# Hybrid encoder layer on eight cores: last query quarter in two chunks, K of heads 2 and 3 inside attention, later pieces for the first quarter

## The chip, the cores and the metric

One Trainium2 chip, all 8 of its cores. Each core computes two of the 16 sequences, one after the other, with the same program; no data goes between cores. The metric is device time in microseconds (us) of the slowest core.

## The reference, cut to what matters

```
h = x + W_o[ rms_norm(gelu(g) * RG-LRU(conv(u))) ++ rms_norm(attention(q, k, v)) ]     # mixer, on rms_norm(x)
h = h + W_down( silu(conv(g')) * conv(val) )                                            # ConvGLU, on rms_norm(h)
out = rms_norm(h)

attention: 8 heads, q and k of 96 (64 + 32 rotated, the rotated part of k shared by all heads), v of 64,
           2048 queries x 2048 keys, both directions, softmax over all keys
```

The model width is 1024, a sequence has 2048 tokens, the feed-forward width is 2816.

## The kernel before

Every engine has its own hand-written list of work in one block, and semaphores (the `Sig` objects: `tick` counts one, `at` is the value to wait for) join the lists. An engine works its list strictly in order, so a wait holds up all that stands behind it. The tokens of a sequence are 16 blocks of 128. Per sequence the stages are: projections and RG-LRU, attention with the output projection beside it, a short tail, the up projection with its convolution (22 steps `j`), the down projection.

**Attention.** The queries are cut into four quarters of 512. Work goes quarter by quarter, head by head, so there are 32 iterations `it` of 16 key blocks, in 256 groups `g` of two key blocks. For a group TensorE makes two score products of 512 columns (`score(g)`, L742) into one of two pairs of PSUM banks, ScalarE takes exp of 128x1024 in one instruction (L1131, tile `PT`), and TensorE multiplies by V in 8 products of 65 columns (L787, `PVM`). `score(g + 2)` waits for the exp of group g. VectorE divides by the sum after each iteration (`pv_scale`, signal `YM`).

**Pieces beside attention.** `beside(s, g)` in the list of TensorE places other products behind the group's own: K of later heads (`later_k_mm`, groups in the table `K_AT`), queries of later blocks (`later_q_mm`, blocks 4 to 8 in `Q_AT`, a half of 384 columns x 2 products in each of two groups, then one block per 16 groups), the sums of squares of the LRU output (`group_mm` in four groups from `STAT_AT`), and the output projection, one product of 512 columns (`o_step`, L721) per group from group 72 on. A block's projection is two halves of 8 products. `group_mm` part 0 waits for the squares of the LRU output (`SQL`, GpSimd) and for `JHD(7, 0)`, the products of query block 7 that VectorE reads from the same PSUM bank.

**A later query block** goes through four engines. TensorE makes its product, VectorE multiplies by cos and sin and copies (`later_q_half`, L1457 to L1459, signal `JHD`), GpSimd adds (`rope_later_q`, L1826 and L1827), and the queue of SyncE issues a DMA transpose into `QT` (`transpose_q`, L439). There is one staging tile `qsl`, so `later_q_half` of block b waits until the transpose of block b - 1 has landed (`QTD`). The list of GpSimd here is: rope of block 4, four squares of `yTl` (L1837), rope of block 5, two squares, the eight loads of the output weights (`load_w_o`, L1802, f32 in DRAM to bf16), rope of block 6, of block 7, and so on.

**Prologue.** TensorE makes K of heads 0 to 3 (`k_mm`, units u = 0 to 7 of two heads x 512 keys), transposes query blocks 0 to 3, and makes V of the 16 key blocks (`v_mm`). ScalarE copies K (L1122, L1124; of units 6 and 7 VectorE copies one head) and the transposed queries (L1116); VectorE copies V (L1420).

**Tail.** What is left of the output projection after the last group (half of block 11 and blocks 12 to 15), each block's norm (square, GpSimd for the power, VectorE to multiply), transposes by TensorE of the attention output (`y_transpose`, L797) and of the normed h (`h_transpose`, L807) and ScalarE's copies of them, with four of the eight tiles of up step 0 (`first_up`, L828) between. The rest of the up projection starts when block 15 is copied (`HNT(15)`).

Of the kernel before, what the change touches and what calls it, by code (L numbers as in the profile page):

```python
# [74 lines left out]
def emit_program(seen):  # L75
# [84 lines left out]
    PT = [sb(f"PT{i}", R + 181248 + 2048 * i, BF16, [2, 512]) for i in range(4)]  # L160
# [6 lines left out]
    NUNIT = 8 * 4 * NB  # L167
    NG = NUNIT // 2
# [217 lines left out]
    K_BANK = (1, 3, 5, 1, 3, 2, 5, 4)  # L386
# [10 lines left out]
    with nc.psum_tensor("ps", [128, 8, 512], F32) as PS, nc.Block() as block:  # L397
# [9 lines left out]
        def _(e):  # L407
# [44 lines left out]
            def attention(s):  # L452
# [12 lines left out]
                for blk in range(12):  # L465
# [9 lines left out]
                    if blk >= 1:  # L475
                        load_residual(s, blk + 3)
                store_h1(s, 11)
                load_residual(s, 15)
# [59 lines left out]
        def _(e):  # L538
# [115 lines left out]
            def fill(n):  # L654
                for _ in range(n):
                    e.matmul(bank(1), w_ukv_b[:, 0:128], ckvT[:, 0:512], start=True, stop=True)
# [11 lines left out]
            def k_mm(s, u):  # L668
                if u == 0:
                    e.wait_ge(*SCN.at(s, 3, 0, 1))  # L670
                if u < 3:
                    e.wait_ge(*QNP.at(s, u, 1))
                elif u == 5 or u == 7:
                    e.wait_ge(*QTE.at(s, (u - 3) // 2))
                else:
                    e.wait_ge(*KEA.at(s, {3: 0, 4: 1, 6: 2}[u]))
# [15 lines left out]
            def later_q_mm(s, blk, half):  # L692
                if blk in (4, 5, 6):
                    e.wait_ge(*KEV.at(s, {4: 8, 5: 12, 6: 14}[blk] + half))
# [9 lines left out]

            def o_step(s, blk, n, k):
                if k == 0:
                    if blk == 0 and n == 0:
                        e.wait_ge(*WO.at(s, 7))
                    if n == 0 and blk + 9 < NB:
                        e.wait_ge(*JHD.at(s, blk + 9, 0))  # L710
                    elif n == 1 and blk + 9 < NB:
                        e.wait_ge(*JHD.at(s, blk + 9, 1))
                    else:
                        e.wait_ge(*H1.at(s, blk - 1, n))
                if k == 4 and n == 0:
                    if blk < 12:
# [4 lines left out]
                i = e.matmul(bank(6 + n), y, w_o_b[k // 4][:, k % 4, n * 512:(n + 1) * 512], start=k == 0, stop=k == 7)  # L721
# [3 lines left out]
            def o_half(s, blk, n):  # L725
                for k in range(8):
                    o_step(s, blk, n, k)

            def score(s, g):
                if g >= 2:  # L730
                    e.wait_ge(*EXPD.at(s, g - 2))
                for a in range(2 * g, 2 * g + 2):
                    it, kb = a // NB, a % NB
                    h, qq = it % 8, it // 8
                    if kb == 0 and h == 0 and qq > 0:
                        for b in range(4):
                            e.wait_ge(*QTD[b].at(s, 4 * qq + b))
                    if kb == 0 and it == 4:
                        e.wait_ge(*KPED[1].at(s, 7))
                    if kb % 4 == 0 and it in (4, 6):  # L740
                        e.wait_ge(*KEV.at(s, it * 2 + kb // 4))
                    i = e.matmul(bank(2 * (g % 2) + a % 2), kt(h)[0:96, tk(kb)], QT[qq % 2][0:96, h, :], start=True, stop=True)  # L742
                i.then_inc(*SMM.tick(s, g))
# [11 lines left out]
            def beside(s, g):  # L755
# [9 lines left out]
                if p >= 5 and t < 8:  # L765
# [6 lines left out]
                if p >= 4 and t >= 8:  # L772
                    o_step(s, p - 4, 0, t - 8)

            def attention(s, g):
                if g > 0 and g + 2 < NG:
                    score(s, g + 2)
                e.wait_ge(*EXPD.at(s, g))
                for a in range(2 * g, 2 * g + 2):
# [1282 lines left out]
```

## Time and profile before

| what | value |
|---|---|
| median of 3 runs | 1936.66 us (1935.89 to 1937.24) |
| the profiled execution, its time | 1938.03 us |
| span of the slowest core (core 1) in it | 1936.5 us; the other cores 1923.4 to 1934.7 us |
| TensorE busy | 1739.2 us, 90% |
| ScalarE busy | 1236.8 us, 64% |
| VectorE busy | 1249.1 us, 65% |
| exp of attention (L1131) | 512 of 1021 ns each, ScalarE idle 34.6 us ahead of them |
| mean granted TensorE clock, core 1 | 0.955 of full speed |

Times in rows count from the first instruction of the span. The profiled execution is 1.4 us above the median, so a difference found in the trace is taken off the median as it is. "Busy" is an average over stages with different limits; what an edit is worth is read in its own stage.

### The profile page before, as it was taken

To read this page: it belongs to the slowest core of one execution; us is meant where nothing else is said; L and a number is where in the kernel's file an instruction comes from. 1 tells how busy PE (TensorE), PEld (TensorE's weight loads), DVE (VectorE), ACT (ScalarE), POOL (GpSimd) and SP (SyncE) were. 2 spreads that over 40 slices of the span, in tenths; PEclk is the share of its full clock that TensorE was granted. 3 is DMA by queue.
4 is the path that set the end of the run, shared out by engine and by line. 5 is a ranking of instruction groups with operands and counts; after the bars stand their busy time and mean duration, and the time that the engine had idled before them with its cause. 6 is when DMAs were issued, how large, how long until landed. Compare 5 with 4: busy or idle time off the path is not lost.

```text
span 1936.5 us, 33512 instructions; the slowest of 8 cores (1923.4 to 1936.5 us)
## 1 busy us (share of the span) xinstructions
PE 1739.2 (90%) x11656; PEld 849.2 (44%) x11656; DVE 1249.1 (65%) x1437; ACT 1236.8 (64%) x1407; POOL 362.4 (19%) x632
## 2 busy tenths in 40 slices
PE   5676688999999999999997666899999999999998
PEld 2322245555444444444553223555554444444443
DVE  3779852453478888954546997244446898987322
ACT  4599988999754444423546998999994444443111
POOL 4600131122211111102440003311121111110000
PEclk8888798999999999999999778999999999999999
DMA  9300052444535454527542002424463545452332
GB/s 243 47 1 0 22 99 45 96 105 102 138 55 66 50 66 49 66 57 221 175 110 68 1 22 64 69 70 112 106 121 82 65 50 65 50 64 51 112 115 101
DMA packets 196915, 155.00 MB, mean 80 GB/s; under 512 B 159504, under 2 KB 166416, under 8 KB 196752
## 3 DMA queue, kind: packets, MB, share of 16 engines
q0 software_dynamic: 109728, 47.07, 20.3%
q1 hardware_dynamic: 87024, 105.79, 19.1%
q8 instruction: 99, 1.62, 0.4%
q14 instruction: 64, 0.52, 0.1%
HBM read 149.02 MB, written 33.55 MB: 94 GB/s over the span
## 4 chain that ended last, share of the span: by engine, by line
PE 78%; ACT 10%; issue 5%; DVE 3%; DMA 3%; POOL 1%; SPq 0%; ACTq 0%; DVEq 0%; POOLq 0%
PE ps L828 31%; PE ps L844 16%; PE ps L742 11%; PE ps L787 5%; PE ps L721 5%; PE ps L604 2%; ACT PT L1131 2%; DMA QT<-qsl 2%; PE ps L561 2%; PE ps L592 2%; PE ps L627 1%; ACT ra L1084 1%; ACT a L1106 1%; PE ps L702 1%; DMA w_in_t<-w_in 1%
## 5 line engine op out<-in xcount | busy, mean ns | idle before, releaser
L828 PE MATMUL ps<-hnT,wupb 128*128 128x512 bf16 x2816 | 614.3, 381 | 2.7 <-ACT hnT L1156 2.7
L1131 ACT ACTIVATE PT<-ps 128x1024 bf16<-128x1024 f32 x512 | 493.9, 1021 | 34.6 <-PE ps L742 20.7
L828 PEld LDWEIGHTS ps<-hnT,wupb 128*128 128x128 bf16 x2816 | 276.5, 98 | 337.6 <-issue 9.7
L1165 ACT ACTIVATE acc<-ps,CST 128x1024 f32<-128x1024 f32 x176 | 211.3, 1200 | 249.6 <-PE ps L828 249.6
L742 PE MATMUL ps<-QT,KT 96*128 96x512 bf16 x1024 | 308.0, 382 | 17.6 <-ACT PT L1131 11.7
L1519 DVE SCALAR_TENSOR_TENSOR acc<-ps,CST,acc 128x1023 f32<-128x1023 f32 (+1 forms) x176 | 225.2, 1280 | 49.2 <-ACT acc L1165 44.8
L787 PEld LDWEIGHTS ps<-VA,PT 128*128 128x128 bf16 x4096 | 193.5, 97 | 128.4 <-issue 10.1
L1523 DVE SCALAR_TENSOR_TENSOR acc<-ps,CST,acc 128x1023 f32<-128x1023 f32 (+1 forms) x176 | 225.8, 1283 | 18.7 <-DVE acc L1519 0.5
L787 PE MATMUL ps<-VA,PT 128*128 128x65 bf16 x4096 | 209.1, 193 | 2.9 <-DVE VA L1420 2.1
L1210 ACT ACTIVATE ysq<-yo 128x1024 bf16<-128x1024 f32 x32 | 33.8, 1056 | 205.4 <-DVE yo L1543 205.4
L1856 POOL DMA_DIRECT2D wupb<-w_up x88 | 78.1, 894 | 464.3 <-PE ps L828 416.0
L844 PE MATMUL ps<-wdbA,actT 128*128 128x512 bf16 x704 | 160.1, 379 | 0.0
L844 PE MATMUL ps<-wdbB,actT 128*128 128x512 bf16 x576 | 134.8, 379 | 0.0
L1543 DVE TENSOR_TENSOR yo<-ps,hr 128x512 f32<-128x512 f32 x64 | 43.5, 689 | 125.9 <-PE ps L844 119.5
L1173 ACT ACTIVATE sgl<-acc 128x2048 f32<-128x2048 f32 x44 | 84.1, 1911 | 59.4 <-DVE acc L1523 59.4
L627 PE MATMUL ps<-xcb,gate_b 128*128 128x512 bf16 x112 | 44.9, 519 | 80.1 <-DVE xcb L1366 44.7
L742 PEld LDWEIGHTS ps<-QT,KT 96*128 96x128 bf16 x1024 | 71.5, 97 | 101.1 <-issue 70.1
L1532 DVE TENSOR_TENSOR actT<-sgl,acc 128x2048 bf16<-128x2048 f32 x44 | 100.9, 2292 | 5.5 <-DVE acc L1523 1.2
L844 PEld LDWEIGHTS ps<-wdbA,actT 128*128 128x128 bf16 x704 | 68.2, 98 | 79.0
L1440 DVE RECIPROCAL SMALL<-ps 128x4 f32<-128x4 f32 x64 | 11.6, 182 | 138.1 <-PE ps L787 137.9
L721 PE MATMUL ps<-w_o_b,yTb 128*128 128x512 bf16 x256 | 88.1, 378 | 3.7 <-ACT yTb L1144 3.7
L1548 DVE SCALAR_TENSOR_TENSOR yo<-yo,STATS,BC 128x1024 f32<-128x1024 f32 x32 | 41.1, 1285 | 75.5 <-POOL STATS L1849 75.5
(188 smaller groups left out, 2115.2 us busy)
## 6 DMA issues: line engine op xcount, KB each, us to landing
wupb<-w_up POOLq DMA_DIRECT2D x88, 256.0 KB, 5.0
xt<-x SPq DMA_DIRECT2D x32, 512.0 KB, 8.4
h1t<-x SPq DMA_DIRECT2D x32, 512.0 KB, 3.9
out<-h1t SPq DMA_DIRECT2D x32, 512.0 KB, 2.7
hr<-out SPq DMA_DIRECT2D x32, 512.0 KB, 4.3
out<-yo SPq DMA_DIRECT2D x32, 512.0 KB, 2.9
wdbA<-w_down POOLq DMA_DIRECT2D x22, 256.0 KB, 6.1
wdbB<-w_down POOLq DMA_DIRECT2D x18, 256.0 KB, 5.7
```

The source lines that it names most:

```text
L721: i = e.matmul(bank(6 + n), y, w_o_b[k // 4][:, k % 4, n * 512:(n + 1) * 512], start=k == 0, stop=k == 7)
L742: i = e.matmul(bank(2 * (g % 2) + a % 2), kt(h)[0:96, tk(kb)], QT[qq % 2][0:96, h, :], start=True, stop=True)
L787: i = e.matmul(bank(4 + it % 2)[:, qb * 66:qb * 66 + 65], PT[g % 4][:, a % 2, qb * 128:(qb + 1) * 128], VA[:, kb * 8 + it % 8, 0:65], star ...
L828: i = e.matmul(bank(part * 4 + t), wupb[j % 2][:, k, part * 128:(part + 1) * 128], hnT[:, t, k, :], start=k == 0, stop=k == 7)
L844: i = e.matmul(bank(2 * pair + n), actT[:, NB - 1 - k, j, :], w, start=j == 0, stop=j == NJ - 1)
L1131: e.activation(out=PT[g % 4][:, :, :], in_=PS[:, 2 * (g % 2):2 * (g % 2) + 2, :], func=AF.Exp).then_inc(*EXPD.tick(s, g))
L1165: i = e.activation(out=acc[part][:, hf * HT:(hf + 1) * HT].rearrange("p (a b) -> p a b", a=2), in_=PS[:, part * 4 + hf * 2:part * 4 + hf * ...
L1173: e.activation(out=sgl[:, :], in_=acc[0][:, :], func=AF.Silu).then_inc(*SIL.tick(s, j))
L1519: e.scalar_tensor_tensor(out=a[:, f0:hi], in0=u[:, f0 - 1:hi - 1], scalar=CST[:, C_FW + jj * 3:C_FW + jj * 3 + 1], in1=a[:, f0:hi], op0=AL ...
L1523: e.scalar_tensor_tensor(out=a[:, f2:hi - 1], in0=u[:, f2 + 1:hi], scalar=CST[:, C_FW + jj * 3 + 2:C_FW + jj * 3 + 3], in1=a[:, f2:hi - 1] ...
L1532: e.tensor_tensor(out=actT[:, :, j, :], in0=sgl[:, :].rearrange("p (b t) -> p b t", b=NB), in1=acc[1][:, :].rearrange("p (b t) -> p b t", ...
L1856: e.dma_start(out=wupb[j % 2][:, :, part * 128:(part + 1) * 128], in_=w_up_v[:, :, col:col + 128]).then_inc(*WUP[j % 2].tick(s, j, part))
```

## The change

It does four things. (1) K of heads 2 and 3 (units 4 to 7) moves from the prologue into groups 3, 4, 7 and 8 of attention, and VectorE alone copies it; two filler products stand between the V products, and the first groups of attention stand between the last V products. (2) The K units of later heads and the query blocks 4 to 8 stand in other groups (`K_AT`, `Q_AT`), and the sums of squares start at group 52 and not 44. (3) The last query quarter is done as two chunks of 256 queries: 16 iterations of 4 groups, a group being four key blocks x 256 queries, so the exp keeps its 128x1024. Blocks 12 and 13 are complete halfway through the quarter. (4) From group 200 on 80 `o_step` products lie in 56 groups (blocks 8 to 12), and blocks 13 to 15 come behind attention; up step 0's four tiles come behind all of the output projection.

```
-    K_AT = {1: 8, 2: 9, 8: 10, 9: 11, 12: 12, 13: 13, 21: 14, 22: 15}
-    Q_AT = {4: 4, 17: 5, 30: 6, 41: 7, 54: 8}
-    STAT_AT = 44
-    LASTD = 10
+    K_AT = {3: 4, 4: 5, 7: 6, 8: 7, 10: 8, 11: 9, 19: 10, 20: 11, 22: 12, 23: 13, 26: 14, 27: 15}
+    Q_AT = {30: 4, 36: 5, 42: 6, 48: 7, 58: 8}
+    STAT_AT = 52
+    LASTD = 11
+    def group(g):
+        if g < 192:
+            return g // 8, [(g % 8 * 2 + i) for i in range(2)], 4
+        return 24 + (g - 192) // 4, [((g - 192) % 4 * 4 + i) for i in range(4)], 2
...
             def score(s, g):
+                w = nq * 128
+                col = blk % 4 * 128
+                for i, kb in enumerate(kbs):
+                    ps = PS[:, 2 * (g % 2) + i * w // 512, i * w % 512:i * w % 512 + w]
+                    m = e.matmul(ps, kt(h)[0:96, tk(kb)], QT[blk // 4 % 2][0:96, h, col:col + w], start=True, stop=True)
...
             def beside(s, g):
-                if p >= 5 and t < 8:
+                if g < 200 and p >= 5 and t < 8:
                     o_step(s, p - 5, 1, t)
...
+                if g >= 200:
+                    for i in range((g - 200) * 80 // 56, (g - 199) * 80 // 56):
+                        o_step(s, 8 + i // 16, i // 8 % 2, i % 8)
...
-                o_half(s, 11, 1)
-                first_up(s, 0, 0)
-                y_transpose(s, 12)
-                o_half(s, 12, 0)
...
+                o_part(s, 13, 0, 0, 8)
+                o_part(s, 13, 1, 0, 8)
+                y_transpose(s, 14)
+                o_part(s, 14, 0, 0, 4)
+                o_part(s, 14, 1, 0, 4)
+                y_transpose(s, 15)
+                o_part(s, 14, 0, 4, 8)
+                o_part(s, 14, 1, 4, 8)
...
+                h_transpose(s, 12)
                 first_up(s, 0, 0)
-                y_transpose(s, 12)
+                h_transpose(s, 13)
```

**TensorE around the first sum of squares.** `IG,sqL` is `group_mm`, `w_uq_b,cqT` a half of a later query block, `QT,KT` scores and `VA,PT` the products with V. Before, groups 42 to 44:

```order
L702 MATMUL ps<-w_uq_b,cqT 128x384 [waits later_q_products]
L702 MATMUL ps<-w_uq_b,cqT 128x384
L742 MATMUL ps<-QT_133,KT_136 128x512 [waits p_done]
L742 MATMUL ps<-QT_133,KT_136 128x512
L787 MATMUL ps<-VA,PT_157 128x65 [waits p_done]
L787 MATMUL ps<-VA,PT_157 128x65 x7
L742 MATMUL ps<-QT_133,KT_136 128x512 [waits p_done]
L742 MATMUL ps<-QT_133,KT_136 128x512
L787 MATMUL ps<-VA,PT_154 128x65 [waits p_done]
L787 MATMUL ps<-VA,PT_154 128x65 x7
L751 MATMUL ps<-IG_48,sqL 128x1 [waits yl_squared,later_q_products]
L751 MATMUL ps<-IG_48,sqL 128x1 x15
```

Of the change, groups 51 and 52:

```order
L780 MATMUL ps<-QT_133,KT_136 128x512 [waits p_done]
L780 MATMUL ps<-QT_133,KT_136 128x512
L829 MATMUL ps<-VA,PT_157 128x65 [waits p_done]
L829 MATMUL ps<-VA,PT_157 128x65 x7
L780 MATMUL ps<-QT_133,KT_136 128x512 [waits p_done,kT_by_dve]
L780 MATMUL ps<-QT_133,KT_136 128x512
L829 MATMUL ps<-VA,PT_154 128x65 [waits p_done]
L829 MATMUL ps<-VA,PT_154 128x65 x7
L789 MATMUL ps<-IG_48,sqL 128x1 [waits yl_squared,later_q_products]
L789 MATMUL ps<-IG_48,sqL 128x1 x15
```

The first product of the sums stands eight groups later and still waits for the products of query block 7.

**TensorE behind attention.** `IDENT,yn` is a transpose of the attention output, `IDENT,hn` one of the normed h, `hnT,wupb` an up tile. Before, from the last product with V on:

```order
L721 MATMUL ps<-w_o_b_51,yTb_165 128x512
L721 MATMUL ps<-w_o_b_50,yTl 128x512 [waits h1_done]
L721 MATMUL ps<-w_o_b_50,yTl 128x512 x3
L721 MATMUL ps<-w_o_b_51,yTb_165 128x512 x4
L828 MATMUL ps<-hnT,wupb_177 128x512 [waits w_up_in0,hnT_in0,hnT_in1]
L828 MATMUL ps<-hnT,wupb_177 128x512 x7
L797 MATMUL ps<-IDENT,yn_160 128x128 [waits y_attn_normal]
L797 MATMUL ps<-IDENT,yn_160 128x128 x3
L721 MATMUL ps<-w_o_b_50,yTl 128x512 [waits h1_done]
L721 MATMUL ps<-w_o_b_50,yTl 128x512 x3
L721 MATMUL ps<-w_o_b_51,yTb_162 128x512 [waits y_attn_T_done]
L721 MATMUL ps<-w_o_b_51,yTb_162 128x512 x3
```

Of the change:

```order
L756 MATMUL ps<-w_o_b_51,yTb_162 128x512 x2
L756 MATMUL ps<-w_o_b_50,yTl 128x512 [waits h1_done]
L756 MATMUL ps<-w_o_b_50,yTl 128x512 x3
L756 MATMUL ps<-w_o_b_51,yTb_163 128x512 [waits yT_in1]
L756 MATMUL ps<-w_o_b_51,yTb_163 128x512 x3
L756 MATMUL ps<-w_o_b_50,yTl 128x512 [waits h1_done]
L756 MATMUL ps<-w_o_b_50,yTl 128x512 x3
L756 MATMUL ps<-w_o_b_51,yTb_163 128x512 x4
L841 MATMUL ps<-IDENT,yn_160 128x128 [waits y_attn_normal,ym_done]
L841 MATMUL ps<-IDENT,yn_160 128x128 x3
```

Behind the last group there is now a whole block (13) whose attention half was transposed by DMA during attention, ahead of the first transpose that needs the last iteration.

## Rows read from the trace of the kernel before

**Rows 1.** Busy time by windows, L1131 alone, last quarter; window, length, busy (count), clock, DMA

```profile
447.20:507.60 60.40, 60.23 (x63) 1.00 0.55 113
```

**Rows 2.** The chain that ended last, one group with half a query block; start, us

```profile
332.50 0.32 PE ps L702 x2
332.82 0.22 PE ps L721
333.04 0.43 PE ps L742 x2
333.47 0.24 PE ps L787 x8
```

**Rows 3.** Timeline of ScalarE, core 1, a run that ends with half a query block

```profile
342.48 6.76 ACT L1131 ACTIVATE PT<-ps 128x1024 bf16<-128x1024 f32 x7 [0.19 <-PE ps L787]
```

**Rows 4.** Timeline of ScalarE, core 1, first sequence; start, duration, count, [idle before <-releaser]

```profile
241.70 1.94 ACT L1131 ACTIVATE PT<-ps 128x1024 bf16<-128x1024 f32 x2 [0.46 <-PE ps L742]
...
299.94 1.02 ACT L1131 ACTIVATE PT<-ps 128x1024 bf16<-128x1024 f32 x1 [3.37 <-PE ps L742]
...
307.69 11.69 ACT L1131 ACTIVATE PT<-ps 128x1024 bf16<-128x1024 f32 x12 [0.27 <-PE ps L742]
319.93 10.59 ACT L1131 ACTIVATE PT<-ps 128x1024 bf16<-128x1024 f32 x11 [0.55 <-PE ps L787]
```

**Rows 5.** Timeline of ScalarE, core 1, second sequence

```profile
1183.53 1.94 ACT L1131 ACTIVATE PT<-ps 128x1024 bf16<-128x1024 f32 x2 [0.46 <-PE ps L742]
...
1255.44 13.50 ACT L1131 ACTIVATE PT<-ps 128x1024 bf16<-128x1024 f32 x14 [0.40 <-PE ps L787]
```

**Rows 6.** Timelines of GpSimd, VectorE and TensorE, core 1, first sequence

```profile
257.48 0.46 POOL L1826 TENSOR_TENSOR qsl<-qu,qu 128x128 bf16<-128x128 f32 x1 [20.54 <-DVE qsl L1459]
...
258.31 7.45 POOL L1837 TENSOR_TENSOR sqL<-yTl 128x1024 bf16<-128x1024 bf16 x4
...
274.58 3.74 POOL L1837 TENSOR_TENSOR sqL<-yTl 128x1024 bf16<-128x1024 bf16 x2
278.26 4.34 POOL L1802 DMA_DIRECT2D w_o_b<-w_o  x8
...
297.38 0.29 DVE L1457 TENSOR_TENSOR qu<-ps,CST 128x128 f32<-128x128 f32 x1 [5.75 <-DMA QT<-qsl]
...
298.35 0.56 PE L751 MATMUL ps<-IG,sqL 128*128 128x1 bf16 x16 [2.71 <-DVE qsl L1459]
```

**Rows 7.** Timelines of GpSimd and VectorE, core 4, first sequence

```profile
273.17 4.34 POOL L1802 DMA_DIRECT2D w_o_b<-w_o  x8
...
289.59 0.29 DVE L1457 TENSOR_TENSOR qu<-ps,CST 128x128 f32<-128x128 f32 x1 [1.63 <-DMA QT<-qsl]
```

**Rows 8.** The tile QT, core 1, 240 to 520 us: issue to landing of its 12 transposes

```profile
DMA to landing us min/median/max: 3.0/3.1/11.8
```

**Rows 9.** Busy time by windows, core 1; length, PE, PEld, DVE, ACT, POOL, clock, DMA, GB/s

```profile
302.00:304.00 2.00, 2.00 (x41) 1.45 (x39) 0.00 (x0) 1.30 (x2) 0.00 (x0) 0.50 0.30 55
```

**Rows 10.** Timeline of TensorE, core 1, from the last group to the up projection

```profile
508.79 0.40 PE L787 MATMUL ps<-VA,PT 128*128 128x65 bf16 x8 [0.38 <-ACT PT L1131]
...
541.78 3.57 PE L828 MATMUL ps<-hnT,wupb 128*128 128x512 bf16 x8 [1.35 <-ACT hnT L1156]
```

**Rows 11.** The chain that ended last, tail of the first sequence

```profile
527.34 1.73 PE ps L721 x8
...
529.29 1.73 PE ps L828 x8
...
532.75 0.45 PE ps L807 x8
```

**Rows 12.** Timelines of ScalarE and TensorE, core 1, end of the prologue

```profile
239.28 0.58 ACT L1122 CAST KT<-ps 64x512 bf16<-64x512 f32 x1
...
241.01 0.59 PE L742 MATMUL ps<-QT,KT 96*128 96x512 bf16 x2 [0.54 <-ACT QT L1116]
```

**Rows 13.** Part 5 of the page: weight loads of the scores; busy us, mean ns

```profile
L742 PEld LDWEIGHTS ps<-QT,KT 96*128 96x128 bf16 x1024 | 71.5, 97 | 101.1 <-issue 70.1
```

More of the change, by code:

```diff
@@ L159, in emit_program @@
     GST = sb("GST", R + 40448, F32, [8, NB])
-    PT = [sb(f"PT{i}", R + 181248 + 2048 * i, BF16, [2, 512]) for i in range(4)]
+    PT = [sb(f"PT{i}", R + 181248 + 2048 * i, BF16, [1024]) for i in range(4)]
     yq = [sb(f"yq{i}", R + 73728 + 8192 * i, F32, [4, 512]) for i in range(2)]
@@ L464, in attention @@
                     transpose_q(s, blk)
-                for blk in range(12):
+                for blk in range(8):
                     if blk % 4 == 0:
@@ L720, in o_step, with o_part @@
                 y = yTl[:, k, tk(blk)] if k < 4 else yTb[blk % 4][:, k - 4, :]
-                i = e.matmul(bank(6 + n), y, w_o_b[k // 4][:, k % 4, n * 512:(n + 1) * 512], start=k == 0, stop=k == 7)
+                i = e.matmul(bank(o_bank(blk, n)), y, w_o_b[k // 4][:, k % 4, n * 512:(n + 1) * 512], start=k == 0, stop=k == 7)
                 if k == 7:
                     i.then_inc(*OMM.tick(s, blk, n))
-            def o_half(s, blk, n):
-                for k in range(8):
+            def o_part(s, blk, n, first, last):
+                for k in range(first, last):
                     o_step(s, blk, n, k)
             def score(s, g):
+                it, kbs, nq = group(g)
+                h, blk = it % 8, first_block(it)
                 if g >= 2:
                     e.wait_ge(*EXPD.at(s, g - 2))
[L732 to L743, printed above, removed]
+                if g == first_group(it) and h == 0 and it > 0:
+                    for b in range(blk, blk + nq):
+                        e.wait_ge(*QTD[b % 4].at(s, b))
+                if g == first_group(4):
+                    e.wait_ge(*KPED[1].at(s, 7))
+                if it in (2, 4, 6) and kbs[0] % 4 == 0:
+                    e.wait_ge(*KEV.at(s, it * 2 + kbs[0] // 4))
+                w = nq * 128
[3 more added lines that the diff above has]
+                    m = e.matmul(ps, kt(h)[0:96, tk(kb)], QT[blk // 4 % 2][0:96, h, col:col + w], start=True, stop=True)
+                m.then_inc(*SMM.tick(s, g))
             def group_mm(s, part):
@@ L944, in _ @@
-                for g in range(NG):
+                    if v in (11, 13):
+                        attention(s, (v - 11) // 2)
+                for g in range(2, NG):
                     attention(s, g)
-                o_half(s, 11, 1)
+                o_part(s, 13, 0, 0, 8)
[5 more added lines that the diff above has]
+                o_part(s, 14, 0, 4, 8)
@@ L1699, in _ @@
                         h_square(s, blk - 1)
[L1700 removed]
+                    if blk % 4 != 3:
                         y_square_attn(s, blk + 1)
@@ new lines, in _ @@
+                pv_scale(s, 24)
+                y_square_attn(s, 9)
+                h1_half(s, 7, 1)
+                y_normalize_attn(s, 9)
+                h_square(s, 7)
+                pv_scale(s, 25)
+                h1_normalize(s, 7)
+                pv_scale(s, 26)
+                h1_half(s, 8, 0)
+                y_square_attn(s, 10)
+                pv_scale(s, 27)
+                y_normalize_attn(s, 10)
+                h1_half(s, 8, 1)
+                h_square(s, 8)
+                pv_scale(s, 28)
@@ L1936, in _ @@
                 rope_later_q(s, 8)
-                for blk in range(12):
+                for blk in range(8):
                     if blk % 4 == 0:
```

347 lines of the change are left out of this document (192 added, 155 removed).

## The prediction, written before the changed kernel ran

> **What bounds the kernel now.** I read the page first, then the timeline of ScalarE in attention, then GpSimd, VectorE and TensorE where ScalarE has gaps, and last the chain that ended last. Each of the two sequences has about 267 us of attention. Where nothing is late, ScalarE sets the pace there: 63 exps in 60.4 us, 0.959 us each [rows 1]. TensorE needs 0.43 + 0.24 + 0.22 = 0.89 us for a group with one product of the output projection [rows 2], so it is less than a tenth faster, and it has no store of work ahead: a group that also carries half a query block (0.32 us) takes 1.21 us, and ScalarE then stands 0.19 us and loses the 0.06 us by which its exps otherwise overlap, 0.25 in all [rows 3]. What TensorE takes above 0.96 in a group is lost.
>
> The first quarter is far off this pace. The first exp starts at 241.70 and exp 64 at 319.93, 78.2 us for 64 [rows 4]; in the second sequence it is 71.9 [rows 5]; at 0.96 it would be 61.4. Part is the prologue's end. The rest is one wait: TensorE stands at its first sum of squares until VectorE has made query block 7, and VectorE waits for the DMA transpose of block 6 [rows 6]. That transpose flies beside the loads of the output weights and landed only 19.1 us after their first issue (278.26 to 297.38 [rows 6]; on core 4 it was 16.4 [rows 7]), where a transpose alone takes 3.1 [rows 8]. After the stop TensorE ran at 1.2 GHz (granted clock 0.50 [rows 9]) for some 9 us: five exps take 7.75 us, from 299.94 to 307.69, and not 4.8 [rows 4].
>
> Behind the last group the tail takes 541.78 - 508.79 = 33.0 us until the up projection runs freely [rows 10]. Its eight products of the projection take 1.73, an up tile 1.73 and a transpose of h 0.45 [rows 11]. It holds 72 products of the projection (15.6), 4 tiles (6.9), 5 transposes of h (2.3), 4 small ones (0.9) and the last V products (0.4): 26.1, so some 7 us are idle.
>
> **1, the prologue.** The first scores wait for the copy of query block 3 [rows 12]. Five copies of K, 0.58 each [rows 12], leave ScalarE ahead of it: 2.9 us, exp 0 at 238.8. The K work is not saved but put behind the last V on VectorE, which is not late with it: unit 4 is wanted at group 14 and would be ready near group 3 to 5. The first groups stand between the last V products, for which I allow 2.5 us. Exp 31 then starts at 238.8 + 31 x 0.97 + 2.5 = 271.4.
>
> **2, the first quarter.** Query block 4 now comes in groups 30 and 31, not 4 and 5. Each step behind it follows from the order of the lists. Its second half is ready on VectorE 2.7 us after exp 31 starts (an estimate: exp 1.02, V products 0.24, the half 0.32, VectorE's three operations and the hops), 274.1. GpSimd does the rope (0.83), four squares (7.45), the rope of block 5 (0.83) and two squares (3.7) [rows 6]: 12.9, so the first weight load goes out at 287.1 and not 278.3. Block 6 has its rope behind the eight issues (4.34), and its transpose starts near 292.4, again in the middle of those loads. I take 18.5 us from the first load to the landing, nearer to core 1 (19.1) than to core 4 (16.4), as core 1 is the slowest. So block 6 lands at 305.6.
>
> TensorE meanwhile reaches the sums at group 52: exp 52 would start at 271.4 + 21 x 0.97 = 291.8, so it stands there from about 293.1. It goes on 0.97 us after VectorE does (298.35 against 297.38 [rows 6]), at 306.6: a stop of 13.5 us. ScalarE has exps 53 and 54 ready and is then out of work as well. Exp 55 starts 1.6 us after TensorE resumes, 308.2, and exp 64 nine later: five of them took 7.75 at the low clock, four take 3.9, and half a query block at 1.2 GHz adds some 0.5: 320.3. Before it was 319.93. In the first sequence the edit so gives nothing (+0.4). The second starts 941.83 later, so exp 64 comes at 1262.1 against 1255.44 [rows 5]: +6.7, as before the stop there was small. Sum **+7.1**. With 16.4 for the loads it is +2.9, with 19.1 it is +8.3.
>
> **3, the last quarter.** 80 products lie in 56 groups, so 24 groups have two. A double group costs 0.67 + 0.43 = 1.11 of TensorE, 0.15 above the pace; by [rows 3] all of it is lost, apart from a little that single groups let it catch up. I take 0.14, 24 x 0.14 = 3.3 us per sequence. Lower bound: the mean load, 0.67 + 0.216 x 80/56 = 0.98, 0.02 above the pace, 56 times, 1.2. Upper: every second product in full, 24 x 0.216 = 5.2. Scores of 256 columns have no row. 512 columns take 0.215, 384 take 0.16 and the 65 of V 0.03, weight load included [rows 2], so time goes with the columns and four times 256 should cost what two times 512 do. Their bound above is 0.03 for each of two more products, 64 x 0.06 = 3.8. The divisions double in number on VectorE, which is not the limit. Sum **+6.6**.
>
> **4, the tail.** 2 products of block 12 and 48 of blocks 13 to 15 (10.8), 4 tiles (6.9), 4 transposes of h (1.8), 2 small (0.4), the last V products (0.4), the last copy with its hops (1.35 [rows 10]) are 21.7. Block 13 covers the square, power and multiplication of block 14 but for about 0.6, and the normed block 14 comes about 0.5 late for its transpose, as ScalarE must first copy block 12: 22.7. That is 10.3 less than 33.0, **-20.6** for two sequences. If the idle 7 us stayed, it would be 5.2 each (24 products).
>
> **The sum:** 7.1 + 6.6 - 20.6 = -6.9 us. The profiled 1938.0 becomes 1931.1, the median 1936.7 becomes 1929.8.
>
> **The rivals.** *Short stop.* Block 6 lands soon, since its transpose starts when the loads are less than a third done or because fewer cores load at once. With the 3.1 us of a transpose alone [rows 8] TensorE would go on near 296.5, the clock might hold, and exp 64 would come about 13.5 us sooner in each sequence: -34, 1903. Halfway it is 1915. For it speaks only the median of [rows 8]; against it, that both rows beside the loads ended far later. The Trainium skill (DMA: Bandwidth & Descriptors, Queues, rings and completion order) says that a DMA engine takes turns between its queues packet by packet; by that the transpose would not stand behind all loads, and the time would lie on this rival's side. The landings of 16.4 and 19.1 us show how little that helped.
>
> *TensorE is the limit of the last quarter.* It loses the upper 5.2 us or a little more: +3.8 or more to the sum, 1933.6 to 1937, no difference. For it: no slack is seen in [rows 3].
>
> *Weight loads come out* (slower). 256-column scores need two more weight loads per group, 256 in all, each busy 97 ns [rows 13]. If those were bare, +24.8 us: 1954.6. It decides from 42 ns of a load on, where -6.9 becomes +3.9. Against it: eight V products with their eight loads fit in 0.24 us [rows 2]. The Trainium skill (TensorE: Matmul & The Clock Gate, Back-to-back issue gap) has the load share the spacing, about 81 ns for a pair of 128 columns; by that eight V products would take 0.65 us and every group would be bound by TensorE. Here a V product takes 30 ns, so the trace does not agree.
>
> *Nothing changes* because the waits only move is part of the second rival.
>
> **How the numbers follow.** Forecast 0.48, short stop 0.15, TensorE-bound last quarter 0.22, bare weight loads or a still longer landing 0.15. 0.2% is 3.9 us, about what this measurement can tell from no change: faster below 1932.8, slower above 1940.5. The forecast's own range is 1924 to 1935 (loads 16.4 to 19.1, last quarter 1.2 to 5.2), four fifths of it faster. Faster: 0.39 + 0.15, with a little of the second rival 0.55; slower 0.16; the rest 0.29. The range of 8 in 10 reaches into the short stop and past the second rival: 1906 to 1943.
>
> **What would show it.** Exp 0 about 2.9 us sooner. TensorE idle 10 to 14 us ahead of L789 in both sequences, released by VectorE, that by the landing of `QT`; granted clock 0.5 behind it. In the last 56 groups exps 1.0 us apart on average. From the last V products to the free up projection 23 us. The forecast is wrong if the stop is short or absent, if a product of the projection waits in the last quarter for a transposed block or `h1_done`, or if the tail stays above 27 us.

## The result and the profile after

The changed kernel takes 1932.08 us (median of 9 runs, 1929.53 to 1934.35) against 1937.24 (median of 9 runs of before). The ratio is 0.9963, with a 95% interval of 0.995 to 0.9977: 7.2 us faster, between 4.5 and 9.7. Here and below a ratio is one of means (the two medians are 5.2 us apart), and every run's time and ratio leaves out its executions in a slower state that the chip falls into with any kernel. The forecast was 1929.8, a change of -6.9. The profiled execution took 1931.11 us, its slowest core is now core 3 (span 1929.5), and all rows of after are of core 3 unless another is named.

A sum that lands this close says little, for it is made of a large gain and two losses. So the steps are looked at one by one. First ScalarE in the first quarter, sequence 1 and then sequence 2 (start, duration, count, idle before and who ended it); these answer to [rows 4, 5]:

```profile
241.94 1.02 ACT L1161 ACTIVATE PT<-ps 128x1024 bf16<-128x1024 f32 x1 [3.23 <-PE ps L780]
243.67 1.02 ACT L1161 ACTIVATE PT<-ps 128x1024 bf16<-128x1024 f32 x1 [0.71 <-PE ps L780]
...
248.51 50.38 ACT L1161 ACTIVATE PT<-ps 128x1024 bf16<-128x1024 f32 x51 [0.52 <-PE ps L780]
311.76 1.02 ACT L1161 ACTIVATE PT<-ps 128x1024 bf16<-128x1024 f32 x1 [12.87 <-PE ps L780]
...
324.33 11.59 ACT L1161 ACTIVATE PT<-ps 128x1024 bf16<-128x1024 f32 x12 [0.83 <-PE ps L829]
```

```profile
1174.88 1.02 ACT L1161 ACTIVATE PT<-ps 128x1024 bf16<-128x1024 f32 x1 [0.94 <-PE ps L780]
...
1246.48 1.02 ACT L1161 ACTIVATE PT<-ps 128x1024 bf16<-128x1024 f32 x1 [14.21 <-PE ps L780]
...
1258.87 6.76 ACT L1161 ACTIVATE PT<-ps 128x1024 bf16<-128x1024 f32 x7 [0.40 <-PE ps L780]
```

Exps 4 to 54 run in one piece, 51 in 50.38 us, and then ScalarE is idle for 12.87 us (14.21 in sequence 2). From exp 0 to exp 64 it is 324.33 - 241.94 = 82.4 us and 1258.87 - 1174.88 = 84.0 (exps 55 to 63 lie between the second and the third row of sequence 2). Each of the 8 cores has this stop in both sequences, 9.5 to 14.3 us. Before, no core waited there longer than the 3.37 us of [rows 4], and three cores less than 1.

Who makes it stop is seen on GpSimd, VectorE and TensorE, as in [rows 6]:

```profile
278.40 0.46 POOL L1894 TENSOR_TENSOR qsl<-qu,qu 128x128 bf16<-128x128 f32 x1 [40.65 <-DVE qsl L1474]
...
279.23 7.44 POOL L1905 TENSOR_TENSOR sqL<-yTl 128x1024 bf16<-128x1024 bf16 x4
...
287.45 3.74 POOL L1905 TENSOR_TENSOR sqL<-yTl 128x1024 bf16<-128x1024 bf16 x2
291.14 4.34 POOL L1870 DMA_DIRECT2D w_o_b<-w_o  x8
...
309.20 0.29 DVE L1472 TENSOR_TENSOR qu<-ps,CST 128x128 f32<-128x128 f32 x1 [15.67 <-DMA QT<-qsl]
...
310.17 0.56 PE L789 MATMUL ps<-IG,sqL 128*128 128x1 bf16 x16 [12.21 <-DVE qsl L1474]
```

The eight loads from issue to landing (the tile w_o_b):

```profile
DMA to landing us min/median/max: 5.2/10.1/13.7
```

The rope of block 4 comes first in GpSimd's list and is not ready before group 31; it sat idle 40.65 us for it. Before, that rope came 20.9 us sooner; now the squares and weight loads stand waiting behind it, and the first load goes out 12.9 us later than before (291.14 against 278.26). The transpose of block 6 then flies beside the loads, VectorE waits 15.67 us for it, TensorE 12.21 for VectorE. The first sums run at a granted clock of 0.50 again, as in [rows 9] (windows: length, PE, PEld, DVE, ACT, POOL, clock, DMA share, GB/s):

```profile
311.00:319.00 8.00, 8.00 (x100) 5.11 (x99) 1.19 (x6) 4.88 (x5) 3.23 (x3) 0.50 0.18 35
```

The prologue is best read from ScalarE's table load to its first exp, here on core 1:

```profile
224.53 1.28 ACT L1098 ACT_TABLE_LOAD   x1
...
235.83 1.02 ACT L1161 ACTIVATE PT<-ps 128x1024 bf16<-128x1024 f32 x1 [1.39 <-PE ps L780]
```

11.3 us; before it was 13.7 on the same core (the table load started at 227.98, exp 0 at the 241.70 of [rows 4]).

The last quarter, ScalarE's exps alone in the window from exp 192 to the start of exp 255, answers to [rows 1]:

```profile
436.60:499.50 62.90, 61.19 (x64) 1.00 0.57 121
```

63 exps in 62.9 us and not in 60.4. The tail answers to [rows 10]; below it, from the same timeline, one group with four scores of 256 columns:

```profile
515.11 0.40 PE L829 MATMUL ps<-VA,PT 128*128 128x65 bf16 x8 [0.20 <-ACT PT L1161]
...
519.51 0.38 PE L841 MATMUL ps<-IDENT,yn 128*128 128x128 bf16 x4
...
526.90 0.61 PE L851 MATMUL ps<-IDENT,hn 128*128 128x128 bf16 x8
...
538.21 7.07 PE L874 MATMUL ps<-hnT,wupb 128*128 128x512 bf16 x32 [1.35 <-ACT hnT L1184]
```

```profile
513.17 0.60 PE L780 MATMUL ps<-QT,KT 96*128 96x256 bf16 x4
513.61 0.41 PE L829 MATMUL ps<-VA,PT 128*128 128x65 bf16 x8
```

The tail is 538.21 - 515.11 = 23.1 us and was 33.0. The four scores take 513.61 - 513.17 = 0.44 us; two of 512 took 0.43 [rows 2].

The gain goes on behind the point where this tail ends. Before, TensorE stood idle for 2.67 us ahead of the last transposes of h and for 1.35 more ahead of the free up projection, and its first 16 products there took 6.0 us at a mean granted clock of 0.57. Of the change, only the 1.35 are left so close to it, and the 16 products take 3.5 us at 1.00. Before (core 1) the wait and a window with 17 products, then a window of after (core 3), also with 17:

```profile
539.76 0.66 PE L807 MATMUL ps<-IDENT,hn 128*128 128x128 bf16 x8 [2.67 <-DVE hn L1507]
```

```profile
541.80:547.80 6.00, 6.00 (x17) 2.19 (x18) 3.54 (x3) 2.04 (x2) 0.00 (x0) 0.57 0.13 50
```

```profile
538.20:541.70 3.50, 3.49 (x17) 1.61 (x18) 2.42 (x2) 2.08 (x2) 0.00 (x0) 1.00 0.02 5
```

It is so on every core and in both sequences: 4.8 to 6.2 us before, 3.4 to 3.5 in after. On the two slowest cores that is 4.9 us less for both sequences together.

In part 5 of the page the exps' idle time grew, from 34.6 us before:

```profile
L1161 ACT ACTIVATE PT<-ps 128x1024 bf16<-128x1024 f32 x512 | 496.7, 1022 | 55.2 <-PE ps L780 47.9
```

ScalarE waits 20.6 us more and the kernel is still faster: the tail lies behind the last exp, and this row doesn't count it.

### The profile page after: what moved, and what is told of

The parts are those of the page before. It is cut to its first block, busy times and chain, and to the rows that moved or that the text cites. A ratio compares the mean times of both kernels' runs of the same rounds, so it can differ in the third digit from the quotient of the medians.

```text
span 1929.5 us, 34110 instructions; the slowest of 8 cores (1917.4 to 1929.5 us)
## 1 busy us (share of the span) xinstructions
PE 1730.6 (90%) x11898; PEld 876.2 (45%) x11898; DVE 1267.6 (66%) x1493; ACT 1222.5 (63%) x1377; POOL 355.9 (18%) x632
## 3 DMA queue, kind: packets, MB, share of 16 engines
q0 software_dynamic: 109728, 47.07, 20.6%
## 4 chain that ended last, share of the span: by engine, by line
PE 70%; ACT 16%; issue 6%; DVE 3%; DMA 3%; POOL 2%; ACTq 0%; DVEq 0%; POOLq 0%; SPq 0%
PE ps L874 31%; PE ps L890 16%; ACT PT L1161 9%; PE ps L780 7%; PE ps L756 4%; PE ps L829 3%; PE ps L639 2%; PE ps L627 2%; PE ps L596 1%; PE ps L662 1%; DMA QT<-qsl 1%; DMA w_in_f<-w_in 1%; POOL sqL L1905 1%; ACT ra L1115 1%; ACT a L1137 1%
## 5 line engine op out<-in xcount | busy, mean ns | idle before, releaser
L780 PE MATMUL ps<-QT,KT 96*128 96x512 bf16 (+1 forms) x1280 | 309.8, 339 | 16.1 <-ACT PT L1161 11.3
L1238 ACT ACTIVATE ysq<-yo 128x1024 bf16<-128x1024 f32 x32 | 33.8, 1056 | 206.4 <-DVE yo L1558 206.4
L780 PEld LDWEIGHTS ps<-QT,KT 96*128 96x128 bf16 x1280 | 101.7, 97 | 100.0 <-issue 65.0
L890 PEld LDWEIGHTS ps<-wdbB,actT 128*128 128x128 bf16 x576 | 56.4, 98 | 67.9
L756 PE MATMUL ps<-w_o_b,yTb 128*128 128x512 bf16 x256 | 87.1, 379 | 0.0
```

What stands on the lines that cost most here:

```text
L756: i = e.matmul(bank(o_bank(blk, n)), y, w_o_b[k // 4][:, k % 4, n * 512:(n + 1) * 512], start=k == 0, stop=k == 7)
L780: m = e.matmul(ps, kt(h)[0:96, tk(kb)], QT[blk // 4 % 2][0:96, h, col:col + w], start=True, stop=True)
L890: i = e.matmul(bank(2 * pair + n), actT[:, NB - 1 - k, j, :], w, start=j == 0, stop=j == NJ - 1)
```

## The experiments

All ratios are to the kernel before, from runs on the same chip. First two that take the change apart.

**old_quarter**: constants, K and Q pieces and prologue of before, last quarter and tail of after.

```diff
-    K_AT = {3: 4, 4: 5, 7: 6, 8: 7, 10: 8, 11: 9, 19: 10, 20: 11, 22: 12, 23: 13, 26: 14, 27: 15}
-    Q_AT = {30: 4, 36: 5, 42: 6, 48: 7, 58: 8}
-    STAT_AT = 52
+    K_AT = {1: 8, 2: 9, 8: 10, 9: 11, 12: 12, 13: 13, 21: 14, 22: 15}
+    Q_AT = {4: 4, 17: 5, 30: 6, 41: 7, 54: 8}
+    STAT_AT = 44
```

> The changed kernel with its prologue and first quarter put back as before (pieces of K of heads 2 and 3 in the prologue by both engines, old places of the K and Q pieces and of the sums of squares), the last quarter in chunks and the tail as changed. By the measured parts (tail 9.8 less per sequence, last quarter 2.4 more) it takes 1922 us (1919 to 1926): 7 to 10 us less than the changed kernel. If the parts are not additive, because the slower last quarter or the tail only pays for the cores that the first quarter left late, it lies within 3 us of 1932.

Measured: 1922.7 us, ratio 0.9908 (0.9884 to 0.9933), 17.8 us less than before. The tail is as short as in after, 532.90 - 509.84 = 23.1:

```profile
509.84 0.40 PE L832 MATMUL ps<-VA,PT 128*128 128x65 bf16 x8 [0.20 <-ACT PT L1178]
...
532.90 3.40 PE L877 MATMUL ps<-hnT,wupb 128*128 128x512 bf16 x15 [1.35 <-ACT hnT L1201]
```

**quarter_only**: the kernel before with the new constants, prologue and first quarter alone (the same lines the other way round).

> The kernel before with only the new prologue and first quarter; last quarter and tail as before. By the parts it is slower than before by 7 to 9 us: 1943 to 1947. If the gain of the prologue outweighs the stop on the slowest core it lies within 2 us of 1937; if the stop costs its whole 12 us in each sequence with nothing gained ahead of it, 1960.

Measured: 1950.26 us, ratio 1.0051 (1.0034 to 1.0068), 9.9 us more than before, where 7 to 9 were expected (1943 to 1947). It has the same stop (core 3):

```profile
310.09 1.02 ACT L1114 ACTIVATE PT<-ps 128x1024 bf16<-128x1024 f32 x1 [13.22 <-PE ps L738]
```

1.0051 x 0.9908 = 0.9959, and the whole change has 0.9963: the halves add up. More than half of what last quarter and tail give together is lost in the first quarter. The next runs ask by what.

**wo_late**: the changed kernel with the weight loads behind the rope of block 7, and **wo_first**: all squares and all loads ahead of the rope of block 4. GpSimd's list, first in wo_late and then in wo_first:

```diff
                 yl_squares(s, 3, 0)
                 yl_squares(s, 3, 1)
-                load_w_o(s)
                 rope_later_q(s, 6)
                 rope_later_q(s, 7)
+                load_w_o(s)
```

```diff
-                rope_later_q(s, 4)
                 for c in range(1, 3):
                     yl_squares(s, c, 0)
                     yl_squares(s, c, 1)
-                rope_later_q(s, 5)
                 e.wait_ge(*YL.at(s, 3))
                 yl_squares(s, 3, 0)
                 yl_squares(s, 3, 1)
                 load_w_o(s)
+                rope_later_q(s, 4)
+                rope_later_q(s, 5)
                 rope_later_q(s, 6)
```

> The changed kernel with only the w_o loads moved, behind the rope of block 7; the squares of yTl stay between the ropes. Theory of the collision (transposes that share the queues with w_o take 10 to 12 us instead of 3): no transpose of blocks 4 to 7 meets a load, the jump before exp 56 falls to 0 to 3 us, and what is new is a wait of the first o product (group 72) for w_o, 0 to 6 us; time 1905 to 1916. Theory of the squares (it is the 11 us of squares on GpSimd between ropes 4, 5 and 6 that are late): the jump stays at 8 us or more and the time at 1928 or above.

> The changed kernel with one edit in GpSimd's list: all squares of yTl and the eight w_o loads stand ahead of the rope of query block 4; nothing else moves. Main theory: the stop of 9.6 to 14.4 us before exp 56 comes from the place of the w_o loads (issued right ahead of the transposes of blocks 6 and 7) and from the squares between ropes 4 and 5. With both out of the way exp 64 comes 68 to 74 us after exp 0 instead of 80 to 84, so 8 to 13 us less per sequence and a time of 1905 to 1914 us against 1932.1. Rival A (the chain of transposes of blocks 4 to 7 is too long at any place of the loads): the jump stays over 8 us and the time within 3 us of 1932. Rival B (the loads now collide with block 4's transpose instead, so the stop is only moved): a jump of 3 to 6 us stays, and the time is 1912 to 1920.

**wo_late**, measured: 1909.2 us, ratio 0.9836 (0.9814 to 0.9858), from moving one line. The squares stayed where they were, and the stop is gone, so the loads made it. Exp 64 comes 66.9 to 67.2 us behind exp 0 in sequence 1 on seven cores. That no transpose of blocks 4 to 7 meets a load did not hold: block 7's is issued 0.24 us behind the first load. On core 5 it lands after 6.5 us and exp 64 isn't late, on core 0 after 15.6 and exp 64 waits 8.7 us. ScalarE, VectorE and TensorE of core 5:

```profile
244.15 59.54 ACT L1161 ACTIVATE PT<-ps 128x1024 bf16<-128x1024 f32 x60 [0.52 <-PE ps L780]
304.52 10.59 ACT L1161 ACTIVATE PT<-ps 128x1024 bf16<-128x1024 f32 x11 [0.83 <-PE ps L829]
317.66 1.02 ACT L1161 ACTIVATE PT<-ps 128x1024 bf16<-128x1024 f32 x1 [2.55 <-PE ps L780]
...
315.26 0.29 DVE L1472 TENSOR_TENSOR qu<-ps,CST 128x128 f32<-128x128 f32 x1 [6.45 <-DMA QT<-qsl]
...
316.22 0.43 PE L756 MATMUL ps<-w_o_b,yTl 128*128 128x512 bf16 x1 [2.05 <-DVE qsl L1474]
```

The wait at exp 75 that was expected is there (2.55 us), but not for what was expected. The product stands at L756 for query block 9 on VectorE, and that for the landing of a transpose, 6.45 us: now block 8's flies beside the loads. In sequence 2 exp 55 waits 0.8 to 2.0 us, which was expected of the squares, and exp 64 comes 68.9 to 72.3 us behind exp 0.

**wo_first**, measured: 1917.16 us, ratio 0.9877 (0.9858 to 0.9896). Its rival B holds: the collision moved to the transpose of block 4, and ScalarE stands at exp 45 for 3.7 to 7.5 us in sequence 1 (3 to 6 were expected) and for 1.4 to 5.6 in sequence 2. Core 1:

```profile
270.20 2.12 POOL L1870 DMA_DIRECT2D w_o_b<-w_o  x4 [5.76 <-PE ps L720]
...
288.47 0.29 DVE L1472 TENSOR_TENSOR qu<-ps,CST 128x128 f32<-128x128 f32 x1 [13.17 <-DMA QT<-qsl]
...
289.44 0.80 PE L732 MATMUL ps<-w_uq_b,cqT 128*128 128x384 bf16 x2 [5.12 <-DVE qsl L1474]
...
291.24 1.02 ACT L1161 ACTIVATE PT<-ps 128x1024 bf16<-128x1024 f32 x1 [5.99 <-PE ps L780]
```

The last four loads go out at 270.2, when unit 15 of K frees their buffer. The transpose that follows is issued at 275.9 and lands at 288.3, 18.1 us behind the issue of the first of them.

**split_wo** parts the loads around the transposes: squares and four loads ahead of the rope of block 4, four behind that of block 7. Against the list of wo_first:

```diff
-                load_w_o(s)
+                load_w_o(s, 0, 4)
                 rope_later_q(s, 4)
                 rope_later_q(s, 5)
                 rope_later_q(s, 6)
                 rope_later_q(s, 7)
+                load_w_o(s, 4, 8)
```

> The changed kernel with GpSimd's list in another order: all squares of yTl and four of the eight w_o loads ahead of the rope of block 4, the other four loads behind the rope of block 7. If the small waits left when all loads are late (0.9 to 2.6 us at exp 75, where the first o product waits for w_o, and 1 to 2 us at exp 55 of sequence 2, where the squares stand between ropes) come from the lateness of w_o and from the squares, both vanish: exp 64 at 66 to 68 us after exp 0 in both sequences, no wait at exp 75, and 1903 to 1909 us against 1910.4. If four loads are enough to hold up block 4's transpose, a jump of 2 to 5 us appears at exp 44 to 46 and the time is 1911 to 1917.

Measured: 1903.04 us, ratio 0.981 (0.9796 to 0.9825). No core waits over 0.4 us at exp 45, 55 or 75. On three cores exp 64 waits 2.3 to 5.1 us in one of the sequences. On core 5 it waits for block 7's transpose, issued at 296.15, 0.24 us behind the first of the last four loads:

```profile
295.91 2.17 POOL L1870 DMA_DIRECT2D w_o_b<-w_o  x4
...
308.86 1.01 PE L780 MATMUL ps<-QT,KT 96*128 96x512 bf16 x2 [4.57 <-DMA QT<-qsl]
```

**split_wait** makes GpSimd wait for that landing.

```diff
+                e.wait_ge(*QTD[3].at(s, 7))
                 load_w_o(s, 4, 8)
```

> The kernel with the loads split, and GpSimd waits until the transpose of block 7 has landed before it issues the last four w_o loads. In the run with the loads split only, those loads are issued within 0.5 us of that transpose, and on cores 0, 5 and 6 (sequence 1 or 2) exp 64 waited 2.4 to 5.1 us for it, on the other cores 0.4 to 0.9. If the two collide by chance of order, no core waits over 1.2 us at exp 64 in either sequence, and the slowest core's span falls by 2 to 5 us: 1898 to 1902 us against 1903.0. If the loads are now too late (the first o product is in group 72, some 8 us behind them), a wait of 1 to 4 us appears at exp 74 to 76 and the time is 1902 to 1907. If the transpose of block 7 is slow for another reason, the waits at exp 64 stay.

Measured: 1902.9 us, ratio 0.9823 (0.9808 to 0.9837). In the profiled execution (1899.03 us) no core waits over 0.9 us at exp 64 in either sequence, so what was said of the collision holds. The forecast of the time, 1898 to 1902, missed: the median did not move. Core 5, GpSimd and ScalarE:

```profile
302.22 2.16 POOL L1870 DMA_DIRECT2D w_o_b<-w_o  x4 [5.34 <-DMA QT<-qsl]
...
247.66 59.51 ACT L1161 ACTIVATE PT<-ps 128x1024 bf16<-128x1024 f32 x60 [0.52 <-PE ps L780]
308.00 13.50 ACT L1161 ACTIVATE PT<-ps 128x1024 bf16<-128x1024 f32 x14 [0.83 <-PE ps L829]
```

**no_double** prices the last quarter. It leaves out o products 2, 3 and 6 of every eight in blocks 8 to 12.

```diff
-                    for i in range((g - 200) * 80 // 56, (g - 199) * 80 // 56):
-                        o_step(s, 8 + i // 16, i // 8 % 2, i % 8)
+                    for i in range((g - 200) * 50 // 56, (g - 199) * 50 // 56):
+                        o_step(s, 8 + i // 10, i // 5 % 2, (0, 1, 4, 5, 7)[i % 5])
```

> The kernel with the loads split, and o products 2, 3 and 6 of every eight left out in blocks 8 to 12 (so this part of the computation is missing): 50 products in the last 56 groups, none with two, 30 fewer in all. It tells the price of the groups with two products from that of the 256-wide scores and chunk ends. The prediction's 0.14 us for each of 24 double groups: the last quarter (exp 192 to 255) falls from 62.9 us to 59.5 to 60.5 and the time by 5 to 7 us. If the chunks cost it, it stays above 62 us and the time falls by under 2 us.

Measured: 1899.53 us, ratio 0.979 (0.9776 to 0.9805), 3.5 us less than split_wo on the same chip, where 5 to 7 were expected. The last quarter of core 3:

```profile
430.90:491.50 60.60, 60.41 (x64) 1.00 0.81 141
```

60.6 us without doubled groups, where before had 60.4. So the 256-wide scores and the doubled divisions cost about 0.2 and the 24 double groups 62.9 - 60.6 = 2.3, 0.10 each. The parting isn't quite clean: 50 products in 56 groups leave six groups with none, so a little of the 2.3 may be theirs and the 0.2 may be a little more. (In sequence 1 exp 251 waits 0.4 to 2.4 us on five other cores, and on core 4 the quarter is 64.4 us, so the time falls by less than 2 x 2.3.)

**more_beside** goes on in the change's direction: block 13's products too lie beside attention.

```diff
-                    for i in range((g - 200) * 80 // 56, (g - 199) * 80 // 56):
+                    for i in range((g - 200) * 96 // 56, (g - 199) * 96 // 56):
...
-                o_part(s, 13, 0, 0, 8)
-                o_part(s, 13, 1, 0, 8)
-                y_transpose(s, 14)
                 o_part(s, 14, 0, 0, 4)
                 o_part(s, 14, 1, 0, 4)
+                o_part(s, 15, 0, 0, 4)
+                o_part(s, 15, 1, 0, 4)
+                y_transpose(s, 14)
```

VectorE's list in the last quarter is put in another order for it (`h1_half` of blocks 9 to 13 between other `pv_scale`); its lines are not shown.

> The kernel with split and waiting loads, and one more o block (13) moved from the tail beside the last 56 groups: 96 products there, 40 groups with two instead of 24; in the tail the first halves of the products of blocks 14 and 15 stand ahead of the transpose of y 14. Going on in the direction of the change: the last quarter grows by 16 double groups times the measured 0.09 us, 1.4 us. If every o product in the tail is on its path, the tail (last exp to the first full up tile, 23.2 us) falls by 3.5 us and the time by 3 to 5 us against the 1903 of the kernel it is built on. If the 3.5 us of block 13's products only cover the chain square, reciprocal root, normalize ahead of the transpose of y 14 (its transpose came 4.4 us behind the last exp in the changed kernel), the tail falls by 0 to 1.9 us and the time lies within 2 us of 1903.

Measured: 1903.59 us, ratio 0.9813 (0.9778 to 0.9848), no gain over split_wait. Last quarter, tail and the new wait, core 3:

```profile
430.90:497.60 66.70, 62.16 (x63) 1.00 0.67 134
```

```profile
481.01 0.38 PE L756 MATMUL ps<-w_o_b,yTl 128*128 128x512 bf16 x1 [1.32 <-DVE h1t L1506]
...
498.77 0.40 PE L829 MATMUL ps<-VA,PT 128*128 128x65 bf16 x8
...
519.31 5.99 PE L874 MATMUL ps<-hnT,wupb 128*128 128x512 bf16 x27 [1.35 <-ACT hnT L1182]
```

The tail falls from 23.1 to 519.31 - 498.77 = 20.5, 2.6 of the 3.5 us of products. So both theories of the tail missed, each by about 0.8: 2.6 of the 3.5 us were on the path, the rest was cover. But the last quarter grows by 3.8, of which 1.6 is a wait for VectorE at exp 240, in its new order, and 2.2 are 16 more double groups, 0.14 each. Two blocks behind gives what three give.

Two runs look at the prologue. **split_pro** puts both first scores together and starts attention earlier, **no_fill** leaves out the fillers.

```diff
                         score(s, 0)
-                    if v == 8:
                         score(s, 1)
-                    if v in (11, 13):
-                        attention(s, (v - 11) // 2)
+                    if v in (8, 10, 12, 14):
+                        attention(s, (v - 8) // 2)
```

```diff
-                    if v < 11:
-                        fill(s, 2)
```

> The same, and the scores of group 1 right behind those of group 0, the first four attention groups between V products 8 and 14 instead of two between 11 and 13. Exps 0 to 7 take 9.5 us where eight in a row take 7.6; if their gaps come from where the list puts scores 1 and 2, exp 7 comes 1 to 2 us sooner after exp 0 and the time is 2 to 4 us under the run with the loads split. If V products (paced by VectorE's casts of 0.67 us) bind, exp 7 and the time stay within 1 us.

> The kernel with the loads split and the 18 fillers between V products (their result is never read) left out. If they only hold TensorE's clock up, the granted clock in the window of the V products falls or stays and exp 7 comes at the same time or later, 0 to 3 us per sequence. If they stand in the way of the first scores (exp 0 came 2.3 to 2.9 us sooner than before where 2.9 was forecast), exp 0 comes 0.3 to 1 us sooner.

**split_pro**, measured: 1903.66 us, ratio 0.9814 (0.9799 to 0.9829). Exps 0 and 1 now run without a gap, and exp 7 comes 9.9 us behind exp 0 instead of 9.4: the gaps went to later exps. Core 1:

```profile
237.94 1.94 ACT L1160 ACTIVATE PT<-ps 128x1024 bf16<-128x1024 f32 x2 [1.41 <-PE ps L780]
...
242.08 2.19 ACT L1160 ACTIVATE PT<-ps 128x1024 bf16<-128x1024 f32 x2 [0.95 <-PE ps L780]
244.95 1.02 ACT L1160 ACTIVATE PT<-ps 128x1024 bf16<-128x1024 f32 x1 [0.68 <-PE ps L780]
```

Exp 7 and the time stay within 1 us, as expected if the V products hold these exps wherever a score stands among them; no run shows that by itself.

**no_fill**, measured: 1906.2 us, ratio 0.9827 (0.9813 to 0.9842), so some 3 us more than split_wo, with intervals that overlap. It parts the cores. On five of them exp 7 comes 9.0 us behind exp 0 in sequence 1, 0.4 sooner than with fillers, on cores 0, 5 and 6 at 11.1 to 11.2. Windows of core 0 (length, TensorE's busy time, its granted clock, DMA share, GB/s), no_fill and then split_wo:

```profile
240.00:247.00 7.00, 6.48 (x30) 0.50 0.00 0
```

```profile
241.00:248.00 7.00, 6.73 (x57) 1.00 0.00 0
```

The kernel is as slow as its slowest core, and where the granted clock is 0.50 without fillers the way to exp 7 is 1.7 us longer.

## Why the forecast held, step by step

**Prologue: right on 14 of 16 starts.** From ScalarE's table load (start of the row `ACT_TABLE_LOAD`) to exp 0 it was 13.7 us on all cores before and is 10.8 to 11.4 on 14 of the 16 starts, 2.3 to 2.9 less (forecast 2.9). On two starts, one of them core 3's first, it is 13.1, only 0.6 less: the row has 3.23 us idle, released by TensorE, and not by ScalarE's own copies. Why TensorE is late on these two stays open. Exp 31 comes 32.8 to 33.1 us behind exp 0, forecast 32.6.

**First quarter: the mechanism right, the sum too small.** The stop of TensorE was put at 13.5 us and is 12.21 and 13.55 (8.9 to 13.7 over all cores), that of ScalarE, 13.5 too by the same working, is 12.87 and 14.21. From the first load to VectorE's resumption it is 309.20 - 291.14 = 18.1 us in sequence 1 and 19.6 in sequence 2 (18.5 taken), from exp 0 to exp 64 82.4 and 84.0 (81.5). quarter_only prices prologue and first quarter together at 9.9 us (6.6 to 13.2) where the sum had +7.1. Between the two slowest cores, 1 before and 3 after, the stretch from table load to exp 64 grew by 12.8 us in the two sequences together: 3.4 of the missing 5.7 are longer ways from exp 0 to exp 64, 2.3 are core 3's late first exp. What the forecast did not see is how little holds this stop: one line in GpSimd's list.

**Last quarter: the term was mis-sized.** +3.3 us per sequence was forecast and 62.9 - 60.4 = 2.5 came (2.1 in sequence 2, 60.8 before and 62.9 after). The step that failed is "I take 0.14" for a double group, "by [rows 3] all of it is lost, apart from a little": 0.10 is. Likely the single groups between let TensorE catch up more; that is argued, not shown. With 96 products instead of 80, there are fewer of these, and the next 16 double groups cost 0.14 each. 256-wide scores cost what 512-wide ones do, as taken, 0.44 against 0.43 us a group; their upper bound of 3.8 a quarter was never near.

**Tail: right, 0.4 off, but a term is missing.** 23.1 us against 22.7, so -9.9 and not -10.3 per sequence. The sum stops where the up projection runs freely. That its first 16 products would take 6.0 us at the lower clock before and 3.5 after is in no step: -4.9 us, put at nothing without a reason. old_quarter prices steps 3 and 4 together at -17.8 us (-22.5 to -13.0), the forecast had -14.0. The rows of after give 2.5 + 2.1 - 19.9 = -15.3, and -20.2 with those 4.9.

**The sum: close in part by luck.** Between the two slowest cores it is +12.8 for prologue and first quarter (forecast +7.1), +4.6 for the last quarter (+6.6), -19.9 for the tail (-20.6) and -4.9 behind it (none): -7.4, and the span fell by 7.0. A loss that was put 5.7 too low and a gain that was left out cancel.

**The rivals.** *Short stop* did not come: beside the loads the transpose of block 6 landed late on every core. By the Trainium skill (DMA: Bandwidth & Descriptors, Queues, rings and completion order) a DMA engine takes turns between its queues packet by packet. The trace agrees, and it shows why this does not help. The transpose is small in bytes and large in packets: 1056 of them for 0.26 MB, where the eight loads have 1152 for 2.10 MB. Packets, MB and share of the 16 engines, core 3 of after: a transpose alone (279 to 283 us), then both queues from 301 to 306 us (q0 are the loads of GpSimd, q1 is the transpose):

```profile
q1 hardware_dynamic: 1056, 0.26, 33.7%
```

```profile
q0 software_dynamic: 445, 0.81, 94.7%
q1 hardware_dynamic: 411, 0.11, 15.2%
```

While both have work they start about as many packets each, so each small packet of the transpose waits for a large one of the loads, and the transpose needs nearly as many turns as all eight loads have. It is issued at 296.55 and lands at 309.0, 0.4 us behind the last load. What failed is the step from the rule to "would not stand behind all loads". But that stop is avoidable, and the price that rival put on its absence, 13.5 us per sequence, is about what split_wo has: 1903 us. *TensorE as the limit of the last quarter* asked for 5.2 us per sequence and got 2.5. *Bare weight loads* are out: four scores of 256 in 0.44 us, two of 512 in 0.43. By the Trainium skill (TensorE: Matmul & The Clock Gate, Back-to-back issue gap) a pair of a weight load and a product of 128 columns takes about 81 ns, so eight take 0.65 us (an estimate). The prediction held this against V products, which have 65 columns and fit in 0.24; the closer row is that of eight transposes of 128 columns with their loads, 0.45 [rows 11], and the trace does not agree there either.

Open: a lone transpose starts its packets about 1.2 us after its issue, that of block 6 about 4; why, nothing here shows. No run changed the number of packets by itself. In split_wo on core 5 the turns are not the whole story: from 301 to 306 us only 57 packets of the loads start beside 412 of the transpose, and the engines are still busy all the time. Nor is it known why split_wait, which has no wait left at exp 64 in its profile, has the median of split_wo. One thing blurs it: in the traces the way from the free up projection to the next sequence's table load differs between the cores of split_wo by 5 us (625.5 to 630.8), and what sets it stays open.

## What to carry to other kernels

When a piece of work is moved to a later place, look at every engine's list for what stands behind it there. Here the rope of one query block took eight weight loads with it into the middle of a chain of transposes. With loads and squares placed better the same change takes 29 us less (1903.0 against 1932.1), where as made it won 7; moving the loads alone gives 23 of them (wo_late). Part of the 29 the kernel before had lost already, for its transposes met the loads too. Place bulk loads where no short transfer is waited for, in two parts if their buffers come free at different times, and count a transfer's packets and not only its bytes. And moving work from a tail beside a paced loop pays while the loop still has lighter groups to make up for it: the first 24 doubled groups cost 0.10 us each, the next 16 cost 0.14. When a gap of TensorE goes, look behind it too: what runs next may run at the higher clock, which was worth 4.9 us here.

The version to use is split_wo: 1903.0 us, 1.9% under before, and 1.5% under the change as made by the two ratios.

## What the runs showed of the hardware

- A transpose of a query block that flies alone lands 3.0 to 3.1 us after its issue (blocks 4 and 5 in after, core 3). Issued behind the weight loads it lands with the last of them: 12.5 us for block 6 in after, 12.4 for block 4 in wo_first (core 1). Issued 0.24 us behind the first load it does not wait for all that follow: in split_wo, core 5, it lands at 308.7, behind the second load (308.4) and ahead of the third and fourth (309.7 and 311.4), and in wo_late it takes 6.5 us on core 5 and 15.6 on core 0.
- Such a transpose is 1056 packets. Beside the loads, whose packets are larger, the two queues start about as many each (411 and 445 in 5 us).
- The granted clock is 0.50 behind TensorE's stop of 12.2 us, 0.57 over the 6 us behind idle times of 2.67 and 1.35 us in the tail of before, and 0.50 among the V products on three of eight cores of no_fill in sequence 1 (core 0, 230 to 245 us: a mean of 0.61, and 0.77 with fillers).
- Four scores of 256 columns with their weight loads take 0.44 us and two of 512 take 0.43, so the added loads cost next to nothing.
